# Rows of the second feed-forward asked for by GpSimd's queue instead of SyncE's

## What was changed

Loads and stores of row blocks laid in the points of passes 7 to 14 (all for the second feed-forward) go from SyncE's program to GpSimd's, at the same points of the list, except the store of the last block. They have signals of their own, `rows_in` and `rows_out`, and those who waited for the old ones wait for these. Ring pieces, mixer rows, and the rows of passes 0 to 6 (with those asked for in pass 6 for pass 7) stay where they were. At a point that has both, GpSimd does the root of an event laid earlier first.

```diff
--- before.py
+++ after.py
@@ -443,6 +443,8 @@
     c_in = [sig("c_in%d" % i) for i in range(6)]
     x_in = [sig("x_in%d" % i) for i in range(7)]
     y_out = [sig("y_out%d" % i) for i in range(6)]
+    rows_in = [sig("rows_in%d" % i) for i in range(5)]
+    rows_out = [sig("rows_out%d" % i) for i in range(5)]
     ring_in = [sig("ring_in%d" % i) for i in range(NRING)]
     ring_cast = [sig("ring_cast%d" % i) for i in range(NRING)]
     mkv_in = sig("mkv_in")
@@ -657,6 +659,14 @@
         else:
             tmp_prev[job] = held_tmp.get(side)
             held_tmp[side] = job
+
+    POOL_ROWS = [ev[1] for n, evs in enumerate(AT) if PTS[n][0] >= 7 for ev in evs if ev[0] == "load"]
+
+    def x_sig(job):
+        return rows_in[xs_of[job]] if job in POOL_ROWS else x_in[xs_of[job]]
+
+    def y_sig(job):
+        return rows_out[xs_of[job]] if job in POOL_ROWS and job != FINAL else y_out[xs_of[job]]
 
     SQ_DVE = [start_jobs[1], start_jobs[3], start_jobs[7], start_jobs[8]]
     TR_BANK = {("pre", 0, ti, s): (TBK, 4, 5, 6)[s] for ti in range(2) for s in range(4)}
@@ -1135,7 +1145,7 @@
                 return
             _, g, ti, s = job
             pn = 128 if g == 3 else rows(ti)
-            x_in[xs_of[job]].wait_ge(act, job)
+            x_sig(job).wait_ge(act, job)
             wait_junk()
             a = act.activation(out=junk[0:pn], in_=xs(job)[0:pn], func=AF.Square, scale=1.0 / 32, accum_out=st3(job)[0][0:pn])
             ss_done.then_inc(a, job)
@@ -1437,7 +1447,7 @@
         def sq_dve(job):
 
             k = SQ_DVE.index(job)
-            x_in[xs_of[job]].wait_ge(dve, job)
+            x_sig(job).wait_ge(dve, job)
             if k:
                 ss_dve.wait_ge(dve, SQ_DVE[k - 1])
             i = dve.tensor_tensor_reduce(out=gT0[:, NFC - 2:NFC, 0:NT], in0=halves(xs(job)), in1=halves(xs(job)), scale=1.0 / 1024,
@@ -1456,7 +1466,7 @@
                 final_step.then_inc(i, ("yg", h))
             final_step.wait_ge(dve, ("yg", 1))
             rstd_done.wait_ge(dve, FINAL)
-            x_in[xs_of[FINAL]].wait_ge(dve, FINAL)
+            x_sig(FINAL).wait_ge(dve, FINAL)
             for h in range(2):
                 c = slice(h * 512, (h + 1) * 512)
                 i = dve.scalar_tensor_tensor(out=x[:, c], in0=t[:, c], scalar=fin[:, 3:4], in1=x[:, c], op0=ALU.mult, op1=ALU.add)
@@ -1820,6 +1830,21 @@
                 scr_in[0][n - NRING].wait_ge(pool, "st")
             ring_sig(n).then_inc(pool.dma_start(out=ring[:, slot(n), :], in_=w_ff[0][k]), n, 16)
 
+        def load_x(job):
+
+            prev = xs_prev[job]
+            if prev[0] == "pre":
+                xn_done.wait_ge(pool, prev)
+            else:
+                y_sig(prev).wait_ge(pool, prev)
+            _, g, ti, s = job
+            y_out[xs_of["post", 1, ti, s]].wait_ge(pool, ("post", 1, ti, s))
+            x_sig(job).then_inc(pool.dma_start(out=xs(job)[0:rows(ti)], in_=src_rows(job)), job, 16)
+
+        def store_x(job):
+            res_done.wait_ge(pool, job)
+            y_sig(job).then_inc(pool.dma_start(out=dst_rows(job), in_=xs(job)[0:rows(job[2])]), job, 16)
+
         cast_points = {at: k for k, at in enumerate(CASTS_AT)}
 
         def sample_early(k):
@@ -1923,6 +1948,10 @@
             for ev in AT[n]:
                 if ev[0] in ("sq", "sqp"):
                     rstd(ev[1])
+                elif ev[0] == "load" and ev[1] in POOL_ROWS:
+                    load_x(ev[1])
+                elif ev[0] == "store" and ev[1] in POOL_ROWS and ev[1] != FINAL:
+                    store_x(ev[1])
                 elif ev[0] == "mem" and ev[1] in (2, 3):
                     rstd(("pre", 3, 0, ev[1] - 2))
                 elif ev[0] == "op":
@@ -1957,7 +1986,7 @@
                 if prev[0] == "pre":
                     xn_done.wait_ge(sp, prev)
                 else:
-                    y_out[k].wait_ge(sp, prev)
+                    y_sig(prev).wait_ge(sp, prev)
             if k == 5:
                 pt_mm.wait_ge(sp, (job[2], 11))
             if k == 6:
@@ -2072,9 +2101,11 @@
                 small_out[6].then_inc(sp.dma_start(out=o_swa_v_s[:, 0:127, :], in_=swa_v[:, 1:128, :]), "v", 16)
             for ev in AT[n]:
                 if ev[0] == "load":
-                    load_x(ev[1])
+                    if ev[1] not in POOL_ROWS:
+                        load_x(ev[1])
                 elif ev[0] == "store":
-                    store_x(ev[1])
+                    if ev[1] not in POOL_ROWS or ev[1] == FINAL:
+                        store_x(ev[1])
                 elif ev[0] == "meml":
                     for s in range(2):
                         load_x(("pre", 3, 0, s))
@@ -2090,9 +2121,10 @@
                 elif ev[0] == "S":
                     sample(ev[1])
         for k in range(5):
-            last = [job for job, slot_ in xs_order if slot_ == k and job[0] == "post"]
-            if last:
-                y_out[k].wait_ge(sp, last[-1])
+            for out in (y_out[k], rows_out[k]):
+                last = [job for job, slot_ in xs_order if slot_ == k and job[0] == "post" and y_sig(job) is out]
+                if last:
+                    out.wait_ge(sp, last[-1])
         for i, key in enumerate([("mem", 1), "k_p", "v_p", "conv_p", "h_p", "k", "v", "k", "v", "cs", "cs", "h"]):
             small_out[i].wait_ge(sp, key)
```

## The program it belongs to

```python
def rms_norm(x, g):
    xf = x.astype(jnp.float32)
    y = xf * lax.rsqrt(jnp.mean(xf * xf, axis=-1, keepdims=True) + EPS)
    return (y * g.astype(jnp.float32)).astype(x.dtype)

def swiglu(x, w_in, w_out):
    gate, up = jnp.split(x @ w_in, 2, axis=-1)
    return (jax.nn.silu(gate) * up) @ w_out

def decoder_layer(x, lp, mk, mv, conv_buf, h0, swa_cache):
    x = x + 0.5 * rms_norm(swiglu(rms_norm(x, lp['ln_ffn1_pre']), lp['w_ffn1_in'], lp['w_ffn1_out']), lp['ln_ffn1_post'])
    xn = rms_norm(x, lp['ln_mix_pre'])
    ...
    o = jnp.concatenate([o_swa, o_mem, o_rnn], axis=-1) @ lp['w_out']
    x = x + rms_norm(o, lp['ln_mix_post'])
    x = x + 0.5 * rms_norm(swiglu(rms_norm(x, lp['ln_ffn2_pre']), lp['w_ffn2_in'], lp['w_ffn2_out']), lp['ln_ffn2_post'])
```

## Baseline

| | |
|---|---|
| time, median of 3 runs | 2392.98 us (2392.38 to 2634.83) |
| the profiled execution's own time | 2390.32 us |
| its span, slowest of 8 cores | 2388.8 us (cores 2370.5 to 2388.8) |
| TensorE busy | 2327.7 us, 97% |
| VectorE busy | 1224.3 us, 51% |
| ScalarE busy | 1012.0 us, 42% |
| GpSimd busy | 201.7 us, 8% |
| chain that ended last | PE 90%, DMA 3%, DVE 2%, issue 2%, ACT 2%, POOL 1% |
| DMA, over the span | 512.18 MB, mean 214 GB/s |

### Its profile

How to read it: one execution, slowest core, us unless ns; L and a number is a source line. 1 busy time by engine, 2 the same in 40 slices (tenths; PEclk the granted TensorE clock), 3 DMA queues, 4 the chain that set the end, 5 groups by cost and what they waited for, 6 DMA issues and landing times.

```text
span 2388.8 us, 39940 instructions; the slowest of 8 cores (2370.5 to 2388.8 us)
## 1 busy us (share of the span) xinstructions
PE 2327.7 (97%) x13594; PEld 1152.3 (48%) x13594; DVE 1224.3 (51%) x2403; ACT 1012.0 (42%) x2134; POOL 201.7 (8%) x475
## 2 busy tenths in 40 slices
PE   6999999999999999999999999999999999999998
PEld 3665444444444444444444444444444444444584
DVE  4333447445753765475433276546536753754333
ACT  3131246434751753465223275346535732743111
POOL 2011100010010001001101000100100010000000
PEclk9999999999999999999999999999999999999999
DMA  8999875986977759679997464853766466557462
GB/s 170 219 227 236 274 216 181 275 238 167 262 232 236 228 171 304 200 219 234 256 249 250 138 219 175 292 195 116 275 218 220 176 214 220 188 166 255 161 216 88
DMA packets 94742, 512.18 MB, mean 214 GB/s; under 512 B 14176, under 2 KB 14592, under 8 KB 53776
## 3 DMA queue, kind: packets, MB, share of 16 engines
q1 hardware_dynamic: 81584, 427.14, 53.0%
q0 software_dynamic: 7632, 47.32, 12.8%
q10 hardware_dynamic: 5328, 35.17, 4.5%
HBM read 483.61 MB, written 93.20 MB: 241 GB/s over the span
## 4 chain that ended last, share of the span: by engine, by line
PE 90%; DMA 3%; DVE 2%; issue 2%; ACT 2%; POOL 1%; ACTq 0%; DVEq 0%; SPq 0%; POOLq 0%
PE ps L754 41%; PE ps L796 19%; PE ps L745 6%; PE ps L905 6%; PE ps L784 5%; PE ps L880 5%; PE psT L939 2%; PE psT L719 2%; DMA xsb<-x_mid 1%; PE ps L954 1%; PE ps L922 1%; PE ps L901 1%; DMA arena<-mem_kT 1%; DMA wmix<-scr_mi 1%; DMA ring<-w_ff 0%
## 5 line engine op out<-in xcount | busy, mean ns | idle before, releaser
L754 PE MATMUL ps<-xF,ring 128*128 128x512 bf16 x4928 | 1130.3, 382 | 5.3 <-DMA ring<-w_ff 2.9
L754 PEld LDWEIGHTS ps<-xF,ring 128*128 128x128 bf16 x4928 | 471.1, 98 | 561.5 <-issue 38.8
L796 PE MATMUL ps<-ring,gT 128*128 128x512 bf16 x2068 | 472.4, 380 | 1.5 <-DVE tb L1480 1.5
L1515 DVE SCALAR_TENSOR_TENSOR tb<-tb,ps 128x512 f32<-128x512 f32 (+1 forms) x352 | 241.9, 687 | 422.6 <-ACT tb L1199 343.7
L1199 ACT ACTIVATE tb<-ps 128x512 f32<-128x512 f32 x308 | 184.0, 598 | 463.9 <-PE ps L754 449.1
L1519 DVE TENSOR_TENSOR gT<-tb,ps 128x512 bf16<-128x512 f32 (+1 forms) x330 | 227.4, 689 | 196.6 <-PE ps L754 166.1
L796 PEld LDWEIGHTS ps<-ring,gT 128*128 128x128 bf16 x2068 | 196.1, 98 | 228.1 <-issue 10.9
L1175 ACT ACTIVATE junk<-ps 128x1024 bf16<-128x1024 f32 (+1 forms) x96 | 98.2, 1023 | 280.3 <-PE ps L796 162.8
L1266 ACT ACTIVATE arena<-ps,ust 128x256 bf16<-128x256 f32 (+1 forms) x384 | 177.0, 470 | 83.1 <-DVE ust L1566 54.2
L1809 POOL TENSOR_SCALAR stat<-stat 128x1 f32<-128x1 f32 (+1 forms) x199 | 49.9, 251 | 1758.1 <-ACT junk L1175 910.1
L905 PE MATMUL ps<-xM,wmix 128*128 128x512 bf16 x704 | 166.3, 379 | 0.0
(11 more groups left out here) (212 smaller groups left out, 1835.0 us busy)
## 6 DMA issues: line engine op xcount, KB each, us to landing
ring<-scr_ff SPq DMA_DIRECT2D x238, 1024.0 KB, 8.5
xsb<-x_mid SPq DMA_DIRECT2D x96, 512.0 KB, 5.9
xsb<-x_prompt SPq DMA_DIRECT2D x64, 512.0 KB, 8.5
x_mid<-xsb SPq DMA_DIRECT2D x48, 512.0 KB, 8.1
ring<-w_ff POOLq DMA_DIRECT2D x17, 1024.0 KB, 14.4
scr_ff<-ring SPq DMA_DIRECT2D x17, 1024.0 KB, 16.8
scr_ff<-w_ff POOLq DMA_DIRECT2D x17, 1024.0 KB, 13.8
arena<-x_mid SPq DMA_DIRECT2D x32, 512.0 KB, 7.8
```

The source lines that it names most:

```text
L754: m = pe.matmul(ps[:, k, :], lhsT=w[:, kc, c0:c0 + 128], rhs=x[:, kc, 0:NT], start=kc == 0, stop=kc == 7)
L796: m = pe.matmul(ps[0:pn, pk + half, :], lhsT=lt, rhs=out_piece(n)[:, fc % 4, half * 512:(half + 1) * 512], start=fc == 0, stop=fc == NFC - 1)
L1515: i = dve.scalar_tensor_tensor(out=t, in0=t, scalar=1.0, in1=gate, op0=ALU.add, op1=ALU.mult)
```

## A guess before measuring

TensorE was taken to set the pace from pass 7 on, hardly waiting. From 2393 us, plus 3 us for delayed mixer roots, minus 0 us gained, the forecast was 2396 us, with a range of 2387 to 2414 us.

## Timing with the edit

Run time went up by 0.62%.

| | before | after |
|---|---|---|
| time, median of the executions timed for this comparison | 2394.54 us | 2409.29 us |
| ratio, 95% interval | 1 | 1.0062 [1.0044, 1.0079] |
| span of the profiled execution, slowest core | 2388.8 us | 2408.1 us |

The kernel became 14.8 us slower (2409.29 - 2394.54), by the interval 10.5 to 18.9 us. Executions in which a die ran at a lower granted clock (here 2634.83 us before and 2795.42 us after) stand in the medians of this document, but not in its ratios.

A forecast was written before the change was run, and what follows sets the result against it.

The forecast's parts named there:

- Nothing to gain: From pass 7 on, TensorE waits for no ring piece or second feed-forward row: 0 us gained, at most 2.
- the three waits that it names: TensorE's three largest waits from 1200 us to the end, put at 4.9, 3.1 and 2.3 us.
- The mechanism of the risk: On GpSimd, a row load waiting for a store holds back the next norm's reciprocal root: 3 us lost in all.
- six hits of 0.5 us: Mixer roots soon behind a row load, perhaps once in each of passes 7 to 12: 3 us in all.
- the price of a hit: Estimated loss per mixer root delayed behind a row load in passes 7 to 12: 0.5 us.
- the lead that evictions have: Slack in passes 7 to 12 said to take up most of a late root's delay, leaving 0.5 us per hit.
- The slower landing: Transfers GpSimd asks for land later: 11.8 us for 512 KB, against 5.7 us (row load) and 6.2 us (store) on SyncE.
- The forecast of a slowdown to 2460 us: All 14 store waits move to GpSimd, each 5.6 us longer; half of 134 us reaches TensorE. Over 2% slower: chance 0.05.

## Review

### Why the prediction was right, and where its steps missed

The forecast was no change clear of 2%, 2396 us with a range of 2387 to 2414 us. Measured were 2409.29 us, inside the range, 13.3 us above the forecast. That it lies inside is in part luck: the sum had 3 us for a place where nothing was lost, and nothing for the two places where time went. The larger of the two causes of the slowdown is GpSimd as the place of a wait. Four row loads in pass 13 wait for the mixer's stores of the same rows, which on half of the cores land 10.8 to 13.2 us after they were asked for, and the reciprocal root of the next mixer block stands behind them in GpSimd's order. With those four loads alone moved, the kernel was 6.5 us slower (ratio 1.0027 [1.0016, 1.0038]). The second cause is the end: GpSimd's final drain grew from 4.84 to 9.02 us, so that the last barrier waited for it. With everything but the four loads moved, the kernel was 3.8 us slower (1.0016 [1.0002, 1.0029]). Together 10.3 us; the whole change measured 14.8 us, with an interval of 10.5 to 18.9 us.

- **Nothing to gain: right.** The prediction counted 0 us gained, as TensorE waited neither for a weight piece nor for a row of the second feed-forward. (Of the three waits that it names, the third, 2.3 us, is the sum of two.) Relieving SyncE's queue gave back 0.2 us: from within pass 7 to the start of pass 13 the cores take 854.2 us after and 854.4 us before, in the mean.
- **The mechanism of the risk: right, its place and size wrong.** The prediction put six hits of 0.5 us, 3 us in all, on mixer roots in passes 7 to 12. There the moved requests cost nothing. There was one hit, in pass 13, and it took 4.6 to 7.6 us on four of eight cores and 0.5 us on a fifth: the stretch of 100 of TensorE's weight loads around it takes 21.6 us before, and 26.2 to 29.2 us on the four. The step that failed is the price of a hit, and with it the place. The price was put at 0.5 us by the lead that evictions have, and pass 13 was left out, though there a load waits for work of the mixer that is itself just being done. The kernel before showed the length of it: its SyncE queue asked for the same store at 2148.16 us and for the load at 2160.37 us. The lead was real: with the four loads on GpSimd's queue, the ten cores whose store landed within 7.1 us lost nothing there, and the nine whose store took 12.1 us or more lost 5.8 to 8.1 us. A hit is also dearer than its wait: TensorE's wait of 4.0 us cost 5.8 us, because the granted clock was 1.2 GHz for a part of the following microseconds (16 matmuls took 5.30 us in place of 3.62 us).
- **The slower landing: wrong.** The prediction took it that transfers land later when GpSimd asks for them, 11.8 us, a figure of cache loads that cast. Plain rows took 5.6 us, against 5.7 us on SyncE's queue before. The forecast of a slowdown to 2460 us rested on it and fell with it. Waits of GpSimd for y_prompt stores did come (53.1 us in 7 waits, where 14 were taken over in that forecast), and VectorE's wait for feed-forward roots went only from 91.0 to 92.6 us. What GpSimd's side does cost is its own time: a median of 0.59 us for a row load that it asks for, where SyncE's queue took 0.38 us before. The Trainium skill's page "DMA: Bandwidth & Descriptors" (SWDGE vs HWDGE vs iDMA) calls GpSimd's way slower to set up, as software writes the descriptors; the trace agrees, and shows that landing times need not differ.
- **The end: not in the sum.** No term was given to the last barrier. The time from TensorE's last weight load to the end grew by 3.9 us on all eight cores, from 7.1 to 11.0 us.

Open remains the rest of about 4 us between 10.3 and 14.8 us. The two places make at most 11.5 us on any core of the profiled execution (7.6 + 3.9), which the interval of 10.5 to 18.9 us covers. Early in pass 7, at 1229 us, GpSimd stood 20.6 us for a store of the first feed-forward, whose buffer a moved load needs, and asked for three cache loads late, but TensorE's wait for them was 5.5 us in place of 4.9 us. Between TensorE's weight loads 7000 and 7200, early in pass 7, the three kernels with the rows of passes 7 to 12 moved were 0.8 us longer than the other three (24 cores each), with a standard error of 0.7 us: too little to tell. Not settled either is why the store lands late on some cores only. It did so before the change too (7.0 to 7.7 us on four cores, 12.1 to 12.9 us on the other four), and the DMA share in the 10 us after the request was 0.9 or more on all eight cores, so it does not tell them apart.

### What to carry to other kernels

A queue that shares an engine with a short, needed computation must only hold requests whose conditions are met when it comes to them: before moving a request, read in the trace what it waited for on the old queue, one by one, and look up the longest, because a median says nothing of it. Where a request has two conditions, the list of waits shows for the second only what it added to the first: before, the mixer's store stood in it with 0.9 us, behind 10.2 us for another store, though it took 12.1 us to land. Here four of 94 moved requests made 6.5 of the 10.3 us that the experiments account for, and a wait that was free on SyncE's queue was not free on GpSimd. Look also at the last barrier: GpSimd's final drain was over 0.12 us ahead of SyncE's last wait before the change, so nearly all that lengthened it counted.

### What the runs showed of the hardware that was not expected

- The drain at the end of GpSimd's block took 4.84 us with 51 transfers asked for in the program, 5.59 us with 60, 9.82 us with 136 and 9.02 us with 145. It was the same on every core to 0.003 us, whether the last request was 2 us or over 100 us old.
- A wait of TensorE of 4.0 us was followed by a window of 10 us with a granted clock of 0.83 (16 matmuls in 5.30 us in place of 3.62 us); one of 5.1 us, with only four row loads moved, by 16 matmuls in 5.78 us.
- In six profiled kernels the eight cores came to the same weight load (7200) up to 27 us apart (1249 to 1276 us after the first, in the kernel after), ahead of nearly all of what was changed. The slowest core is thus picked from a wide scatter. The late cores were also those whose mixer store in pass 13 landed late: of 29 cores that came there after 1270 us of their span, 24 had it land after 10.5 to 14.8 us; of the 19 earlier ones none took longer than 10.1 us. So the hit fell on the cores that set the time.
